# Two directions in the two column halves: the order of the small products that assemble the chunk inverses on TensorE

### What is the reference?

```python
kb = k * beta[..., None]
vb = v * beta[..., None]
a_mat = jnp.eye(CHUNK) + jnp.einsum('bhnid,bhnjd->bhnij', kb, k) * dec_strict
u_val = lax.linalg.triangular_solve(a_mat, vb, left_side=True, lower=True, unit_diagonal=True)
w_key = lax.linalg.triangular_solve(a_mat, kb * jnp.exp(g)[..., None], left_side=True,
                                    lower=True, unit_diagonal=True)
def step(s, inp):
    u_c, w_c, qk_c, qd_c, ke_c, dl_c = inp
    v_new = u_c - jnp.einsum('bhcd,bhde->bhce', w_c, s)
    o_c = jnp.einsum('bhcd,bhde->bhce', qd_c, s) + jnp.einsum('bhij,bhje->bhie', qk_c, v_new)
    s = s * dl_c + jnp.einsum('bhcd,bhce->bhde', ke_c, v_new)
    return s, o_c
```

### What does the change do?

It changes the order of TensorE's products in three of the four blocks, and the place of one result.
- Second products: per head, 6 products in an order in which the output quarters (32 partitions) are 0, 1, 2, 3, 1, 2. Before they were 0, 1, 2, 1, 2, 3.
- Third products: the two directions alternate head by head, and the backward direction's results go to partitions 64 to 127 (`rows_of(d)`); VectorE's copy reads them there. All waits stand ahead of the block.
- Fourth products: the directions alternate; the block waits for the backward `LZ` copy, which comes after the forward one. Results are where they were.

Three lines fewer before these functions' callers: from there on a line of the changed kernel has a number lower by 3 (L1998 is L1995, L2040 is L2037), the second products are L1964, the third L1977, the fourth L1989.

```diff
--- before.py
+++ after.py
@@ -1607,7 +1607,7 @@
                 if pre:
                     for d in range(2):
                         seen(dve, "zz", d, y + 1)
-                        src = ps[0:CH, tri_bank(d), 0:2 * P].rearrange("p (h n) -> p h n", h=H)
+                        src = ps[rows_of(d), tri_bank(d), 0:2 * P].rearrange("p (h n) -> p h n", h=H)
                         done(V.tensor_scalar(dl[d]["LZ"][0:CH], src, 1.0, None, ALU.mult), "z_copy")
                 if x == -1:
                     window_weights()
@@ -1955,43 +1955,40 @@
             def second_products(y):
                 pe.wait_ge(s["M1_copy"], y + 1)
                 for h in range(H):
+                    for d, c, to_even in ((0, 0, True), (0, 0, False), (0, 1, True), (1, 1, False), (1, 0, False), (1, 1, True)):
+                        t = tile_of(d, y)
+                        m, even, odd = lane_blocks(t, d, h, c)
+                        o = 2 * P + d * P + h * Q
+                        inv, mid = XN[group_of(t, d)][even, :, m], M1[even, d, h, :]
+                        left, right = (inv, mid) if to_even else (mid, inv)
+                        last = M(ps[even if to_even else odd, tri_bank(0), o:o + Q], left, right, start=True, stop=True)
+                last.then_inc(s["M2_ps"], 1)
+
+            def third_products(y):
+
+                seen(pe, "tt_off", 1, y + 1)
+                seen(pe, "tt_low", 1, y)
+                for d in range(2):
+                    landed_at(pe, "lz_in", d, y + 1)
+                for h in range(H):
                     for d in range(2):
-                        t = tile_of(d, y)
-                        for c in range(2):
-                            m, even, odd = lane_blocks(t, d, h, c)
-                            o = 2 * P + d * P + h * Q
-                            inv, mid = XN[group_of(t, d)][even, :, m], M1[even, d, h, :]
-                            if d == 0 or c == 1:
-                                last = M(ps[even, tri_bank(0), o:o + Q], inv, mid, start=True, stop=True)
-                            if d == 1 or c == 0:
-                                last = M(ps[odd, tri_bank(0), o:o + Q], mid, inv, start=True, stop=True)
-                last.then_inc(s["M2_ps"], 1)
-
-            def third_products(y):
-
-                seen(pe, "tt_off", 1, y + 1)
-                for d in range(2):
-                    b = dl[d]
-                    landed_at(pe, "lz_in", d, y + 1)
-                    if d:
-                        seen(pe, "tt_low", 1, y)
-                    for h in range(H):
+                        b, own = dl[d], rows_of(d)
                         inv = b["TT"][y % 2][CH:P, h, CH:P] if d == 0 else TX[CH:P, h, :]
-                        last = M(ps[0:CH, tri_bank(d), h * CH:h * CH + CH], b["LZ"][CH:P, h, :], inv, start=True, stop=True)
-                    done(last, "zz")
+                        last = M(ps[own, tri_bank(d), h * CH:h * CH + CH], b["LZ"][CH:P, h, :], inv, start=True, stop=True)
+                        if h == H - 1:
+                            done(last, "zz")
 
             def fourth_products(y):
-                for d in range(2):
-                    b = dl[d]
-                    seen(pe, "z_copy", d, y + 1)
-                    for h in range(H):
+                seen(pe, "z_copy", 1, y + 1)
+                for h in range(H):
+                    for d in range(2):
+                        b, own = dl[d], rows_of(d)
                         mid = b["LZ"][0:CH, h, :]
                         o = 2 * P + h * CH
-                        if d == 0:
-                            last = M(ps[0:CH, tri_bank(0), o:o + CH], TX[0:CH, h, :], mid, start=True, stop=True)
-                        else:
-                            last = M(ps[CH:P, tri_bank(1), o:o + CH], mid, b["TT"][y % 2][0:CH, h, 0:CH], start=True, stop=True)
-                    done(last, "tt21")
+                        left, right = (TX[0:CH, h, :], mid) if d == 0 else (mid, b["TT"][y % 2][0:CH, h, 0:CH])
+                        last = M(ps[own, tri_bank(d), o:o + CH], left, right, start=True, stop=True)
+                        if h == H - 1:
+                            done(last, "tt21")
 
             def by_head(k, left, right):
                 for h in range(H):
```

### What does the profiler show before the change?

One profiled execution on the slowest core, in us unless ns is written; L12 is line 12 of the kernel. 1 busy time (PEld: TensorE's weight loads), 2 busy tenths in 40 slices (PEclk: granted clock), 3 DMA queues, 4 the chain that ended last, 5 costly groups with the idle time before them and its releaser, 6 DMA issues.

```text
span 611.3 us, 12119 instructions; the slowest of 8 cores (588.1 to 611.3 us)
## 1 busy us (share of the span) xinstructions
PE 538.2 (88%) x4798; PEld 491.1 (80%) x4798; DVE 395.8 (65%) x909; ACT 248.7 (41%) x529; POOL 254.9 (42%) x228
## 2 busy tenths in 40 slices
PE   0459989889999959999999997889859999999993
PEld 0247989889999959999778885668859999999983
DVE  2346677746669669962888875951236767676763
ACT  3542344355324435241343433333756344444213
POOL 0100007000086423688605999500265677777400
PEclk9969999989999979975999997887988999999997
DMA  8987511232255697683496655296853888887001
GB/s 236 319 252 189 176 36 35 69 104 87 65 127 146 177 275 229 181 264 108 126 304 225 247 200 204 90 341 203 292 159 124 257 262 256 261 262 235 1 2 39
DMA packets 60300, 109.48 MB, mean 179 GB/s; under 512 B 24524, under 2 KB 36372, under 8 KB 59732
## 3 DMA queue, kind: packets, MB, share of 16 engines
q1 hardware_dynamic: 57652, 103.99, 55.0%
q10 hardware_dynamic: 2592, 4.72, 2.1%
HBM read 101.64 MB, written 7.05 MB: 178 GB/s over the span
## 4 chain that ended last, share of the span: by engine, by line
PE 57%; DVE 15%; POOL 7%; DMA 6%; SPq 6%; ACT 5%; issue 3%; ACTq 0%; DVEq 0%
PE ps L2154 9%; PE ps L1790 9%; PE ps L2187 7%; PE ps L1998 5%; PE ps L1792 4%; PE ps L2156 4%; DMA araw<-wts 4%; POOL lanes_late L778 4%; POOL ptmp L775 3%; SPq L515 3%; PE ps L1918 3%; PE ps L2096 3%; DVE acc L1323 3%; PE ps L2166 2%; DMA low_d<-gbL 2%
## 5 line engine op out<-in xcount | busy, mean ns | idle before, releaser
L802 POOL TENSOR_TENSOR flow<-fraw,fhigh 128x1024 fp32r<-128x1024 f32 x40 | 94.2, 2376 | 76.8 <-ACT fhigh L1082 76.8
L1790 PE MATMUL ps<-hH,wH 128*128 128x384 f32 x216 | 76.6, 355 | 4.5 <-ACT zp L919 2.4
L1792 PE MATMUL ps<-hL,wH 128*128 128x384 f32 x216 | 74.2, 344 | 0.0
L1678 DVE SCALAR_TENSOR_TENSOR fa<-ps,cst,fa 128x120 f32<-128x120 f32 (+1 forms) x176 | 60.7, 345 | 6.2
L1790 PE MATMUL ps<-hH,wL 128*128 128x384 f32 x216 | 50.3, 341 | 0.0
L2187 PE MATMUL ps<-prod,fraw 128*128 128x144 f32 x352 | 47.5, 289 | 1.4 <-DVE prod L1697 1.4
L1790 PEld LDWEIGHTS ps<-hH,wH 128*128 128x128 f32 x216 | 41.3, 191 | 7.5 <-issue 5.1
L1918 PE MATMUL ps<-uW,raw 128*128 128x212 f32 (+1 forms) x192 | 47.0, 380 | 0.4 <-ACT zcx L1019 0.4
L2154 PE MATMUL ps<-h2s,fhigh 128*128 128x356 f32 x160 | 46.8, 363 | 0.0
L2187 PEld LDWEIGHTS ps<-prod,fraw 128*128 128x128 f32 x352 | 44.3, 190 | 1.5 <-issue 1.5
L775 POOL TENSOR_TENSOR ptmp<-XT,lanes_late 128x207 f32<-128x207 f32 (+15 forms) x54 | 33.2, 614 | 29.6 <-DVE lanes_late L1449 25.5
(11 more groups left out here) (316 smaller groups left out, 1268.0 us busy)
## 6 DMA issues: line engine op xcount, KB each, us to landing
fraw<-wts SPq DMA_DIRECT2D x66, 512.0 KB, 4.6
raw<-wts SPq DMA_DIRECT2D x37, 512.0 KB, 7.0
wF<-wts SPq DMA_DIRECT2D x28, 512.0 KB, 8.7
kv<-tok_d SPq DMA_DIRECT2D x18, 512.0 KB, 4.7
araw<-wts SPq DMA_DIRECT2D x16, 512.0 KB, 10.5
X<-xT SPq DMA_DIRECT2D x4, 1152.0 KB, 13.1
tok_d<-stage ACTq DMA_DIRECT2D x18, 256.0 KB, 4.6
wX<-wts SPq DMA_DIRECT2D x4, 512.0 KB, 11.8
```

The costliest lines, as they stand in the source:

```text
L802: gp.tensor_tensor(flow[SPLIT[j] % FRING][:], fraw[SPLIT[j] % FRING][:], fhigh[j % HI_SLOTS][:].bitcast(F32), ALU.subtract).then_inc(s["fl ...
L1678: last = V.scalar_tensor_tensor(out, lat[:, dx:dx + COLS, rows_in], w(dy, dx), out, ALU.mult, ALU.add)
L1790: last = M(bank3(side, n), lhs, hH[k][:, c], start=(k == 0 and not lo), stop=bool(lo and k == KT - 1))
L1792: M(bank3(side, n), lhs, hL[k][:, c], start=False, stop=False)
```

### What were the times without the change?

| | |
|---|---|
| time, median of 3 runs | 609.33 us (608.42 to 611.04) |
| time of the profiled execution | 613.14 us |
| its span, slowest core (core 4) | 611.3 us, cores from 588.1 |
| PE busy in it | 538.2 us (88%), 4798 matmul records |
| DVE / ACT / POOL busy | 395.8 / 248.7 / 254.9 us |

### What happened to the run time?

The kernel needs nearly the same time, 0.41% less.

| | changed | before |
|---|---|---|
| median | 609.61 us (20 runs, 606.12 to 649.07) | 611.81 us (20 runs, 608.42 to 634.55) |
| ratio | 0.9959, 95% 0.9939 to 0.9979 | |
| profiled execution | 607.11 us | 613.14 us |
| its span, slowest core | 605.3 us (core 2) | 611.3 us (core 4) |
| PE / DVE / ACT / POOL busy | 532.1 / 399.2 / 250.3 / 254.4 us | 538.2 / 395.8 / 248.7 / 254.9 us |

A forecast was written before the change was run, and what follows sets the result against it. PE, POOL's eliminations and DVE's copies were taken to bound the scan by turns. Step savings of 3.2 us on core 4 and 1.25 on core 1, middle 2.2, gave 609.3 - 2.2 = 607.1 us; range 602.4 to 611.8.

The forecast's parts named there:

- Third and fourth block: PE's third and fourth products: each block takes 0.60 us, saving 0.48 and 0.29 a step where PE sets the pace.
- Rival D: Alternating products over the same rows don't overlap; blocks keep 1.08 and 0.89, total 610.6 us; chance 0.10.
- Second block: PE's second products: new order of output quarters gains zero, bounds 0.1 us either way, block still 0.91.
- The LZ pair: DVE's two LZ copies before the fourth products: 0.74 us; later start cancels the shorter block where DVE sets the pace.
- No ACT or DVE instruction moves: Whole kernel: nothing added or left out, ACT and DVE instructions stay in place, only a few new waits.
- The sum: Savings over the scan's steps: 3.2 us on core 4, 1.25 on core 1, middle 2.2 for ordinary runs.
- rival B: Full effect: PE sets the pace in every step, 9 x 0.77 = 6.9 us, total 602.4; chance 0.18.
- up to 2.3: Steps y=3, 4, 5 on core 4: PE saves up to 2.3 us, all swallowed by DVE's wait at L1472.
- The split of the sum: Gain differs by core: 3.2 us on core 4, 1.25 on core 1, 0.5 on core 5.
- Granted clock after it as before: TensorE's clock after DVE's wait at L1472 in x=5 stays unchanged, though that wait grows 1 to 2 us.
- rival C: Longer wait in x=5 halves PE's clock; 6.6 us on a core that had none, total 613.7; chance 0.12.
- where a wait passes from about 3 to 4: DVE's wait in x=5: threshold in us for half clock, from core 5 (3.00, full) and core 1 (4.09, half).

The follow-up runs named there:

- e6_fill: Changed kernel plus unread matmuls filling TensorE's two pauses in x=5 (6 and 4); median 617.65 us against 617.99 for the kernel before.
- e6b_fill: Changed kernel with the same unread matmuls in the two pauses of x=5, timed again on another chip; median 617.86 us against 619.89 before.
- e8_before_fill: Kernel before, old order of products, with the same unread matmuls in x=5; median 611.50 us against 619.89 without them.
- e7_fill_more: Changed kernel with unread matmuls in x=5 and four more pauses (x=6, x=7, x=8, ahead of the ConvGLU); median 609.41 us against 619.89 before.
- e7b_fill_more: Changed kernel with unread matmuls in x=5 and the four further pauses, timed again; median 612.67 us against 631.99 before.
- e3_second: Kernel before with only the second products' new order; median 608.17 us against 608.75, ratio 1.0006.
- e2_fourth: Kernel before with only the fourth products' directions alternating behind one wait for both LZ copies; median 607.37 us against 608.75, ratio 0.9991.

### Why was the prediction right, and where it was not?

**Third and fourth block, right.** Both take 0.61 where 0.60 was forecast. The argument from the old fourth products, eight records of one half with the drain whatever runs in the other, carried over to halves that both contract over rows 64 to 127. Rival D, no overlap, is out.

**Second block, right in the main.** It went to 1.08 from 1.05, inside its bound of 0.1. That fits the reading that the fullest quarter, which the rotation leaves with 16 records, sets the pace; it is not shown, as no run here made the spread even. Spread evenly, 12 records to a quarter at 57 ns, the block would take an estimated 0.68. The Trainium skill, "TensorEngine Tiling (Array Packing)", Theoretical Speedup, has up to four times for a dimension of 32 or less, which stays untried too.

**The LZ pair, mis-sized.** "A pair of copies takes 0.74, so the second ends 0.37 after the first" took the copies as unchanged. They were not: the backward one now reads partitions 64 to 127 and writes 0 to 63. The pair takes 0.86 in the whole and in the third products alone, and 0.74 in the fourth alone. So the DVE-paced steps, which the prediction put at "zero, within 0.05", pay 0.12 more than it allowed for (1.52 from the pair's start to the backward KV products, in place of 1.41). There are more of them, too: on core 0 the pair ends at 291.84, 319.60, 332.81, 364.90 and 384.18 and the fourth block starts 0.05 to 0.06 later each time, x=2 and x=3 among them, which were PE's on core 4 before. "No ACT or DVE instruction moves" was true of their order and missed that one of them changed its source. Whether it is the other partitions or the shift from them to 0 to 63 that costs is open.

**The sum, right in total.** 2.2 us were forecast and 2.5 measured, and rival B's 6.9 did not come. Why not is shown: POOL's elimination ended when it did while PE saved beside it, and 24 products more in each of y=3 to 5 cost nothing, while the same in y=7 and 8 cost their 2.8 us. The first products of y=2, 3 and 6 give the steps between, first on core 4 before (y=2, y=3, y=6), then on core 0 now:

```profile
305.13 1.08 PE L1951 MATMUL ps<-XT,Nc 32*32 32x32 f32 x32
...
318.64 1.08 PE L1951 MATMUL ps<-XT,Nc 32*32 32x32 f32 x32
...
362.20 1.03 PE L1951 MATMUL ps<-XT,Nc 32*32 32x32 f32 x30
```

```profile
293.95 1.03 PE L1951 MATMUL ps<-XT,Nc 32*32 32x32 f32 x30
...
306.75 1.08 PE L1951 MATMUL ps<-XT,Nc 32*32 32x32 f32 x31
...
349.23 0.97 PE L1951 MATMUL ps<-XT,Nc 32*32 32x32 f32 x28
```

The saving from y=3 to y=6 was itself only 1.1 us (43.56 to 42.48) and not "up to 2.3", since DVE paces more of those steps; it was swallowed anyway. The one step from y=2 to y=3, where PE sets the pace, gave 0.71 (13.51 to 12.80) where 0.77 was forecast, and POOL started that much earlier. For y=6 zero was forecast, and from the transpose's end to the third products of y=7 it is 16.0 us at full clock in both orders. For core 5, y=7 and y=8 were to give 0.5; by the segments at full clock they give 0.3, and the copies' 0.12 would be part of what is missing.
The split of the sum, 3.2 on core 4 and 1.25 on core 1, is not shown: the clock moves single spans by more than that, and the measured interval, 1.3 to 3.7, holds nearly all between the two. That the middle was hit is partly luck. What y=0 gave can't be told apart either: PE was late there on seven cores, with half-clock stretches between 234 and 269 us, mostly ahead of the changed blocks, and DVE's wait at x=1, up to 3.0 before, is 0.03 on these seven. So the total agrees, and the sum behind it is confirmed in its large terms only.

**The clock, wrong.** "Granted clock after it as before" failed, and one of the prediction's own signs of being wrong came up: half-clock stretches on cores without one. The wait did grow on the cores that had 3.0, to 4.1 to 4.7, by 1.1 to 1.6 us (1 to 2 were forecast), but on cores 1, 3 and 4, which had 4.09, 4.67 and 4.66, it is 4.08, 4.08 and 4.67: no growth there. The two cores that had no half-clock stretch, 5 (3.00) and 6 (0.03), now have one, at 4.64 and 4.67, which is rival C's mechanism. But the point from which it decides, "where a wait passes from about 3 to 4", was read from two cores and falls on the trace of before itself: cores 0 and 2 waited 3.03 us and had the stretch, core 5 waited 3.00 and had none. What else decides is open. That most cores had it already, the argument against C, held, and is why C did not set the result. Its price of 6.6 is the top of what was measured. From the transpose's end to the third products of y=7 core 5 went from 16.0 (the 16.1 of the prediction, 16.01 by the rows) to 22.5, 6.4 more, and core 6 from 18.4 to 21.8; all cores with the stretch, in both kernels, took 19.1 to 22.7, so 3.1 to 6.7 over core 5's 16.0.
That the pause brings the clock down is shown. With the pause filled no stretch began in it on 40 of 40 cores (`e6_fill`, `e6b_fill`, `e8_before_fill`, `e7_fill_more`, `e7b_fill_more`; on 8 of them the wait was 0.03 to 0.46, so there was hardly a pause). With the wait cut to 1.21 or less the stretch was missing on 10 of 16 cores, 3.4 us long on five and 17.1 on one. With nothing done to it it was there on 8 of 8. The fillers end the pause and add work at once; the repeats of y=3 to 5 stand ahead of the pause and only shorten it. The Trainium skill, "TensorE: Matmul & The Clock Gate", HAM oscillation, puts such falls down to pauses between groups of matmuls; these runs agree, with 0.50 after a pause of 3.45 us on PE.
So part of what the new order saves can be taken back: on average it lengthens the pause, by 0.5 to 0.7 us. What that cost in the 2.5 us is not settled, as the cores that were to lose it, 5 and 6, were not the slowest.

### What carries over to other kernels?

Small products that use different column halves of TensorE run side by side if they alternate in the order, and the block then takes what the records of one half take by themselves; but look at what reads the results, as a copy from other partitions can take longer (0.12 us a pair here), which is paid wherever it sets the pace. Count a saving only between the gates that another engine sets: here what y=3 to 5 save ends in a wait for POOL, and DVE's pace takes part of the rest. Ahead of such a gate faster PE work only makes its pause longer, and a longer pause can halve the clock behind it, so filling the pause may be worth more than the saving; where PE comes late and has no pause, the fillers cost their own time.

### What was not expected of the hardware?

- The same copy of 64 partitions by 256 floats out of PSUM takes 0.74 us for a pair with both sources in partitions 0 to 63, and 0.86 with the second source in 64 to 127.
- Two products of 64 x 64 in different column halves start 10 ns apart and keep their pace of 0.06 us a record each, also when both contract over the same rows.
- Useless work shortened a stretch of the kernel: by about 4 us of the 39.4 us segment with fillers in one pause, or with repeated products ahead of it, each time with the granted clock at 1.00 over the 30 us where it had been 0.83. No device time shows this gain for the fillers of x=5 alone.
- The clock's answer to a wait of DVE of about 3.0 us in x=5 differs from core to core. With 3.03 the stretch was there twice (cores 0 and 2 before, 6.8 and 17.1 us long), with 2.99 to 3.01 it was 3.4 us long three times (cores 6 and 7 of `e3_second`, core 5 of `e2_fourth`) and missing twice (core 5 before, core 4 of `e3_second`).
